# Memory attention of a two-block layer: fp32 products for scores and output, or three rounded products each

## The chip, the cores and the metric

The kernel runs on one core of one Trainium2 chip. Its time is the device time of one execution in microseconds (us), the median over several runs. The engines are named as in the profile: PE (TensorE matmuls), PEld (TensorE weight loads), DVE (VectorE), ACT (ScalarE), POOL (GpSimd) and SP (which issues most transfers).

## The reference, cut to what matters

Two transformer blocks run one after the other on 1024 tokens of width 1024. The change concerns one part of the first block: attention of the tokens over 256 memory rows.

```python
S, D_MODEL, N_MEM, XA_HEADS, XA_HEAD_DIM = 1024, 1024, 256, 4, 256

def cross_attn(h, mem_n, wq, wkv, wo):
    B, S, _ = h.shape
    q = (h @ wq).reshape(B, S, XA_HEADS, XA_HEAD_DIM)
    k, v = jnp.split(mem_n @ wkv, 2, axis=-1)
    k = k.reshape(B, N_MEM, XA_HEADS, XA_HEAD_DIM)
    v = v.reshape(B, N_MEM, XA_HEADS, XA_HEAD_DIM)
    s = jnp.einsum('bshd,bmhd->bhsm', q, k).astype(jnp.float32) * (XA_HEAD_DIM ** -0.5)
    p = jax.nn.softmax(s, axis=-1).astype(v.dtype)
    o = jnp.einsum('bhsm,bmhd->bshd', p, v).reshape(B, S, D_MODEL)
    return o @ wo
...
    x = x + cross_attn(rmsnorm(x, xa_norm_g[l]), mem_n, xa_wq[l], xa_wkv[l], xa_wo[l])
```

## The kernel before

**How products are made.** Nearly every projection is a sum of three products of rounded operands (`float32r`): high part by high part, high by low and low by high, where the low part is the value less its rounded part. `dot3` (L1232 to L1234) issues them, one matmul of 128x512 each. Three such matmuls are called a group here. A tile of a projection (128 output features by 1024 tokens) is 16 groups; `gemm_tile` issues it and calls `among(s)` after group `s`, so that other work of PE stands between groups. The attention's own products (L1527 for the scores, L1547 for the output) are fp32 matmuls of fp32 tiles.

**How the memory attention is laid out.** A loop over `w` from 0 to 4, written alike for PE, ACT and DVE, makes windows of 32 steps. In window `w` below 4, PE makes the two query tiles of head `w` (16 groups each, one per step, into the PSUM tiles `gp[0]` and `gp[1]`), and between them does head `w-1`. Window 4 has no query tiles; PE makes early groups of the next projection there (`XO_STEPS` says how many by which step), and head 3. A head is two rounds, one for each half of the tokens, in steps 0 to 15 and 16 to 31. A round goes through these links, each of which waits for the one ahead of it:

- PE scores (`xa_scores_of`, L1527) into the PSUM tile `pa`, which also takes the round's output, so the round before must have been copied out (`xa_y`);
- DVE maximum (L3230, L3232), ACT four exponentials (L2314), DVE division by the sum (L3236, L3240): the probabilities;
- PE eight transposes of them into `pb` (`xa_turn`, L1538), ACT copy to SBUF (L2321, `xa_pt`);
- PE output (`xa_out_of`, L1547) into `pa`, ACT two copies to `yt` (L2326, `xa_y`).

`xa_at(w)` sets the steps of the round at which PE issues scores, transposes and output: 1, 10 and 13 (in window 4: 1, 11 and 14). ACT copies a finished query tile out of PSUM with `evac` (L2086), at steps 16 and 32 of its own list.

**What follows.** The output projection (tiles `T_XO` and on) needs the high part of each row block of `yt` (`hi_y` on ACT, L2288) and its low part (`lo_part` on DVE, L2985). `XO_HIGH` and `XO_LOW` place six of the eight blocks in windows 3 and 4; the last two, and `last_groups` on PE that waits for them, come after window 4. POOL splits each weight tile into a high part (L1017) and a low part (L1026) ahead of its use. Each engine works through its list in order.

Of the kernel before, what the change touches and what calls it, by code (L numbers as in the profile page):

```python
# [252 lines left out]
def build(nc, w_stream, x_t, mem_t, positions, vecs, rows, small_w, pool_w, consts, x_spill, c_rows, out):  # L253
    ctx = ExitStack()
    with ctx:
# [13 lines left out]
        wlo = [sb(f"w_lo{i}", [P, KT, P], F32R) for i in range(2)]  # L269
        const = sb("const", [P, CONST_COLS])  # L270
# [4 lines left out]
        small_hl = sb("small_hl", [P, KT, 2 * N_SMALL], F32R)  # L275
        tiny = sb("tiny", [P, 16, 64])
# [9 lines left out]

        w_ex = sb("w_ex", [P, KT, P], F32R)
# [269 lines left out]
        xa_turned, xa_pt, xa_out, xa_y = sem("xa_turned"), sem("xa_pt"), sem("xa_out"), sem("xa_y")  # L557

# [5 lines left out]
        ff_conv, ff_gate, ff_prod = sem("ff_conv"), sem("ff_gate"), sem("ff_prod")  # L564
# [83 lines left out]
        fx_v = sem("fx_v")  # L648
# [4 lines left out]
        fx_rstd, fx_wide, fx_recip = sem("fx_rstd"), sem("fx_wide"), sem("fx_recip")  # L653
        out_ready = sem("out_ready")
# [43 lines left out]
        def xa_at(w):  # L698

            late = 1 if w == XA_HEADS else 0  # L700
            return 1, 10 + late, 13 + late
# [307 lines left out]
        def _(pool):  # L1009
# [86 lines left out]
            pool.wait_ge(xa_probs, 2 * XA_HEADS - 1)  # L1096
# [130 lines left out]
        def _(pe):  # L1227
# [289 lines left out]
            def xa_scores_of(g, f):  # L1517
                u = 2 * g + f
                if u:

                    pe.wait_ge(xa_y, u)
                else:
                    pe.wait_ge(mem_v, 2)
                pe.wait_ge(tile_out, EV_XQ + 2 * g + 2)
                for q in range(4):
                    for j in range(2):
                        last = mm(pa[:, q * N_MEM:(q + 1) * N_MEM], ck(yt[:, 2 * g + j, :], 4 * f + q),  # L1527
                                  Nf[:, (2 * g + j) * N_MEM:(2 * g + j + 1) * N_MEM], start=(j == 0), stop=(j == 1))
                last.then_inc(xa_scores, 1)

            def xa_turn(g, f):
# [3 lines left out]
                pe.wait_ge(xa_pt, u) if u else pe.wait_ge(mem_v, 2)  # L1535
# [6 lines left out]
            def xa_out_of(g, f):  # L1542
                pe.wait_ge(xa_pt, 2 * g + f + 1)
                for d in range(2):
                    for b in range(2):
                        at = 2 * S + b * D + g * XA_DH + d * P
                        last = mm(pa[:, d * HALF:(d + 1) * HALF], Nf[:, at:at + P], H[:, 3, b * HALF:(b + 1) * HALF],  # L1547
                                  start=(b == 0), stop=(b == 1))
# [2667 lines left out]
```

## Time and profile before

| What | us |
|---|---|
| median of 3 runs (2736.22 to 2737.35) | 2737.21 |
| the profiled execution: its own time | 2744.05 |
| the profiled execution: its span | 2742.3 |
| PE busy in the span | 2676.1 (98%) |
| DVE, ACT, POOL busy | 1574.6, 1116.6, 1037.1 |
| from the start of window 1 to the first scores of window 4 | 115.30 |
| from there to `last_groups` after window 4 | 34.61 |

PE is busy nearly all the time, so a microsecond of PE work counts where PE has other work waiting, and a wait of PE counts in full. The change touches the two stretches in the last rows, and a few steps of window 0 ahead of them.

### The profile page before, as it was taken

What the parts mean: (1) busy time and instruction counts of PE and PEld (TensorE: products, weight loads), DVE (VectorE), ACT (ScalarE), POOL (GpSimd) and SP (SyncE); (2) the same over time, 40 slices, a digit from 0 to 9 for tenths busy, and PEclk for the clock granted to TensorE, in tenths of its full rate; (3) what the DMA queues carried; (4) which work ended last, traced back from release to release, by engine and by line L of the source; (5) the groups of instructions that cost most, each with busy time, mean ns of one, the idle gap of its engine ahead of it and who ended that gap; (6) DMA issues with size and microseconds to landing.
All of it is one profiled execution on the core that took longest, in us unless ns stands there. A gap on an engine that the chain in (4) does not pass through costs nothing.

```text
span 2742.3 us, 35066 instructions
## 1 busy us (share of the span) xinstructions
PE 2676.1 (98%) x13530; PEld 2181.4 (80%) x13530; DVE 1574.6 (57%) x2292; ACT 1116.6 (41%) x1730; POOL 1037.1 (38%) x589
## 2 busy tenths in 40 slices
PE   8999999999999999999999999999998999999998
PEld 6888788777788888778778888888876788888886
DVE  7344643136656565789756666666445455555555
ACT  5332222234444444434445554554434333333442
POOL 4333343224777777100031222222445233333335
PEclk9999999999999999999999999999998999999999
DMA  4012231002222222843422221222122011111114
GB/s 153 32 39 77 101 108 54 23 31 101 77 79 84 79 84 77 307 162 112 154 73 73 73 73 53 67 67 69 52 106 85 31 39 39 39 39 40 41 52 164
DMA packets 116031, 220.03 MB, mean 80 GB/s; under 512 B 32048, under 2 KB 61904, under 8 KB 115744
## 3 DMA queue, kind: packets, MB, share of 16 engines
q1 hardware_dynamic: 109232, 195.78, 21.4%
q10 hardware_dynamic: 6192, 20.18, 1.9%
q8 instruction: 108, 1.77, 0.3%
q0 software_dynamic: 448, 1.88, 0.2%
q14 instruction: 51, 0.42, 0.0%
HBM read 183.14 MB, written 34.67 MB: 79 GB/s over the span
## 4 chain that ended last, share of the span: by engine, by line
PE 86%; DVE 7%; issue 2%; ACT 2%; DMA 2%; POOL 1%; SPq 0%; ACTq 0%; DVEq 0%; POOLq 0%
PE gemm L1232 20%; PE gemm L1233 20%; PE gemm L1234 20%; PE small L1972 2%; PE small L1414 2%; PE small L1232 1%; PE small L1960 1%; PE small L1233 1%; PE small L1234 1%; PE small L1815 1%; PE gemm L1355 1%; PE gemm L1359 1%; PE gemm L1358 1%; PE small L1527 1%; PE small L1547 1%
## 5 line engine op out<-in xcount | busy, mean ns | idle before, releaser
L1232 PE MATMUL gemm<-h_hi,w_hi 128*128 128x512 f32 x2120 | 890.2, 420 | 22.9 <-DVE h_lo L3019 8.8
L1233 PE MATMUL gemm<-h_lo,w_hi 128*128 128x512 f32 x2164 | 858.5, 397 | 0.0
L1234 PE MATMUL gemm<-h_hi,w_lo 128*128 128x512 f32 x1944 | 771.4, 397 | 0.0
L1017 POOL TENSOR_TENSOR w_hi<-w_raw,unit_col 128x1024 fp32r<-128x1024 f32 x110 | 216.3, 1966 | 1006.5 <-PE gemm L1234 912.4
L1232 PEld LDWEIGHTS gemm<-h_hi,w_hi 128*128 128x128 f32 x2120 | 401.9, 190 | 105.8 <-issue 11.6
L1233 PEld LDWEIGHTS gemm<-h_lo,w_hi 128*128 128x128 f32 x2164 | 410.9, 190 | 76.0 <-issue 2.9
L1234 PEld LDWEIGHTS gemm<-h_hi,w_lo 128*128 128x128 f32 x1944 | 367.4, 189 | 88.7
L1026 POOL TENSOR_TENSOR w_lo<-w_raw,w_hi 128x1024 fp32r<-128x1024 f32 x94 | 244.1, 2597 | 12.0 <-DVE w_lo L3178 4.9
L1193 POOL TENSOR_TENSOR w_hi<-w_raw,unit_col 128x1024 fp32r<-128x1024 f32 x32 | 60.6, 1894 | 317.1 <-PE gemm L1234 317.1
L3971 DVE SCALAR_TENSOR_TENSOR xres<-small,rstd_cols,xres 128x128 f32<-128x128 f32 x64 | 22.4, 351 | 159.7 <-PE small L1234 159.2
L2838 ACT ACTIVATE xres<-xres,stat 128x128 f32<-128x128 f32 (+3 forms) x64 | 49.7, 777 | 151.6 <-DVE stat L3977 151.1
L3359 DVE SCALAR_TENSOR_TENSOR small<-norm,vec,small 128x1024 f32<-128x1024 f32 x84 | 106.0, 1285 | 1.5
L2932 ACT ACTIVATE xres<-small 128x512 f32<-128x512 f32 (+2 forms) x96 | 47.0, 490 | 108.2 <-PE small L1960 107.5
L1972 PEld LDWEIGHTS small<-xres 128*128 128x128 f32 x576 | 74.4, 192 | 5.8
L1195 POOL TENSOR_TENSOR w_lo<-w_raw,w_hi 128x1024 fp32r<-128x1024 f32 x32 | 76.7, 2397 | 2.5
L1972 PE MATMUL small<-xres 128*128 128x128 f32 x576 | 74.8, 275 | 0.0
L3230 DVE TENSOR_REDUCE stat<-small 128x4 f32<-128x1024 f32 x8 | 9.8, 1225 | 106.2 <-PE small L1527 106.2
L3330 DVE TENSOR_TENSOR tiny<-gemm,tiny 128x512 f32<-128x512 f32 x22 | 15.2, 691 | 91.5 <-PE gemm L1234 91.5
L2746 ACT ACTIVATE v_new<-small,gdn_cols 128x128 f32<-128x128 f32 x64 | 23.5, 367 | 108.5 <-PE small L1740 108.5
L1185 POOL TENSOR_TENSOR w_raw<-w_raw,vec 128x1024 f32<-128x1024 f32 x32 | 66.3, 2073 | 2.8 <-DMA w_raw<-w_stream 2.8
L2460 ACT ACTIVATE small<-norm,vec 128x1024 f32<-128x1024 f32 x42 | 50.8, 1210 | 36.4 <-DVE norm L3340 20.5
L1960 PEld LDWEIGHTS small<-const,xres 128*128 128x128 f32 x288 | 33.9, 141 | 30.0 <-ACT xres L2932 13.3
(682 smaller groups left out, 5635.2 us busy)
## 6 DMA issues: line engine op xcount, KB each, us to landing
w_raw<-w_stream SPq DMA_DIRECT2D x170, 512.0 KB, 3.5
act_spill<-taps SPq DMA_DIRECT2D x22, 512.0 KB, 2.9
x_spill<-xres ACTq DMA_DIRECT2D x16, 512.0 KB, 2.7
h_hi_f<-w_stream SPq DMA_DIRECT2D x14, 512.0 KB, 4.6
v_gate<-w_stream SPq DMA_DIRECT2D x11, 512.0 KB, 4.1
v_val<-w_stream SPq DMA_DIRECT2D x11, 512.0 KB, 3.4
norm<-w_stream SPq DMA_DIRECT2D x11, 512.0 KB, 4.2
xres<-x_t SPq DMA_DIRECT2D x8, 512.0 KB, 8.4
```

Source lines behind the costliest of these rows:

```text
L1017: nc.gpsimd.tensor_tensor(whi[d][:, :, :], raw[s][:, :, :], unit, ALU.mult).then_inc(w_hi_done, 1)
L1026: nc.gpsimd.tensor_tensor(wlo[d][:, :, :], raw[s][:, :, :], whi[d][:, :, :].bitcast(F32), ALU.subtract).then_inc(w_split, 1)
L1185: nc.gpsimd.tensor_tensor(raw[s][:, :, :], raw[s][:, :, :], gain.broadcast_to([P, KT, P]), ALU.mult).then_inc(w_gained, 1)
L1193: nc.gpsimd.tensor_tensor(whi[s][:, :, :], raw[s][:, :, :], unit, ALU.mult).then_inc(w_hi_done, 1)
L1195: nc.gpsimd.tensor_tensor(wlo[s][:, :, :], raw[s][:, :, :], whi[s][:, :, :].bitcast(F32), ALU.subtract).then_inc(w_split, 1)
L1232: mm(dst, w_hi, a_hi, start=first, stop=False, skip_group_check=onto)
L1233: mm(dst, w_hi, a_lo, start=False, stop=False, skip_group_check=onto)
L1234: return mm(dst, w_lo, a_hi, start=False, stop=last, skip_group_check=onto)
L1414: last = nc.tensor.transpose(ck(dst, n), ck(src, n), ident)
L1960: last = nc.tensor.transpose(ck(pb, b - 4 * r), X4(3 + q % 2)[:, b * P:(b + 1) * P], ident)
L1972: last = mm(ck(pb, 4 + q % 4), ck(X4(0), b), ck(X4(5), b), start=(b == 0), stop=(b == q))
L3359: ins = V.scalar_tensor_tensor(c, Nf[:, v * FP + n:v * FP + n + S], vc("ff_w", 2 * PAIRS * n + q), c, ALU.mult, ALU.add)
```

## The change

Scores and outputs are made by `dot3`: three matmuls of rounded operands for each fp32 matmul. For that, each operand gets a high and a low part:

- **Keys.** ACT copies them from PSUM into `KEYS` (the spare weight buffer `w_ex` and the tile `tiny`) where they went to `norm` before; in window 0 ACT rounds them into `norm` (two copies) and DVE subtracts (two).
- **Values.** ACT's copy now rounds; DVE subtracts into `yt[6:8]` (two). As the last queries will need `yt[6:8]`, ACT copies half of them to `w_ex` in window 2.
- **Queries.** ACT's `evac` rounds. DVE makes the low part from PSUM (`low_query`): the head's first tile whole, at step 19 of its window; its second tile in two halves at step 0 of the next window. A PSUM tile is refilled only after that (`query_lo`).
- **Probabilities.** ACT's copy of the transposed ones rounds; DVE subtracts into `PROBS_LO` (128x1024), between transposes and output (`probs_lo`).

`xa_at` moves the scores from step 1 to 2 and the output from 13 to 15 (14 to 15 in window 4). POOL's split into the buffer `W_XO` waits for all scores, where it waited for the probabilities of the seventh round, as that buffer lies in `head[0:2]`, which now holds the low queries. Some semaphores are reused under other names.

```diff
         def xa_at(w):
 
             late = 1 if w == XA_HEADS else 0
-            return 1, 10 + late, 13 + late
+            return 2, 10 + late, 15
...
-            pool.wait_ge(xa_probs, 2 * XA_HEADS - 1)
+            pool.wait_ge(xa_scores, 2 * XA_HEADS)
             split_slot(T_XO + 2, 0, T_XO // 2 + 2, W_XO)
...
                     pe.wait_ge(mem_v, 2)
+                    pe.wait_ge(*values_lo(2))
                 pe.wait_ge(tile_out, EV_XQ + 2 * g + 2)
+                pe.wait_ge(query_lo, 3 * g + 2 + f)
                 for q in range(4):
                     for j in range(2):
-                        last = mm(pa[:, q * N_MEM:(q + 1) * N_MEM], ck(yt[:, 2 * g + j, :], 4 * f + q),
-                                  Nf[:, (2 * g + j) * N_MEM:(2 * g + j + 1) * N_MEM], start=(j == 0), stop=(j == 1))
+                        m, n = 2 * g + j, 4 * f + q
+                        last = dot3(pa[:, q * N_MEM:(q + 1) * N_MEM], ck(yt_r[:, m, :], n), ck(H_r[:, j, :], n),
+                                    N_r[:, m // 4, m % 4 * N_MEM:(m % 4 + 1) * N_MEM], key_tile(KEYS_LO, m), j == 0, j == 1)
...
                 pe.wait_ge(xa_pt, 2 * g + f + 1)
+                pe.wait_ge(probs_lo, 2 * g + f + 1)
...
-                        last = mm(pa[:, d * HALF:(d + 1) * HALF], Nf[:, at:at + P], H[:, 3, b * HALF:(b + 1) * HALF],
-                                  start=(b == 0), stop=(b == 1))
+                        low, n = (V_LO[b], 2 * g + d) if g < XA_HEADS // 2 else (V_MOVED[b], 2 * g + d - XA_HEADS)
+                        at = slice(b * HALF, (b + 1) * HALF)
+                        last = dot3(pa[:, d * HALF:(d + 1) * HALF], ck(N_r[:, 2 + b, :], 2 * g + d), ck(low, n),
+                                    H_r[:, 3, at], PROBS_LO[:, at], b == 0, b == 1)
...
+                        if w:
+                            pe.wait_ge(query_lo, 3 * w - 2 + 2 * j)
...
                 else:
+                    pe.wait_ge(query_lo, 3 * XA_HEADS)
                     for s in range(32):
...
-                        evac(T_XQ + 2 * h + j, 0, yt[:, 2 * h + j, :], (T_XQ + j) % 2)
+                        evac(T_XQ + 2 * h + j, 0, yt_r[:, 2 * h + j, :], (T_XQ + j) % 2)
+                    if w == 0 and s == 2:
+                        act.wait_ge(tile_out, EV_MEM + KT)
+                        for i in range(2):
+                            A(N_r[:, i, :], KEYS[i], ACT.Copy).then_inc(key_hi, 1)
...
+                    if w == 2 and s == 20:
+                        act.wait_ge(xa_scores, XA_HEADS)
+                        for b in range(2):
+                            act.wait_ge(*values_lo(b + 1))
+                            A(V_MOVED[b], V_LO[b][:, HALF:].bitcast(F32), ACT.Copy).then_inc(values_moved.sem, 1)
...
+            def low_query(h, j, cols):
+
+                dve.wait_ge(tile_out, EV_XQ + 2 * h + j + 1)
+                if h and j == 0:
+                    dve.wait_ge(xa_scores, 2 * h)
+                V.tensor_tensor(H_r[:, j, cols], gp[(T_XQ + j) % 2][:, cols], yt_r[:, 2 * h + j, cols].bitcast(F32),
+                                ALU.subtract).then_inc(query_lo, 1)
+
             for w in range(XA_HEADS + 1):
                 for s in range(32):
+                    if w == 0 and s == 6:
+                        for i in range(2):
+                            dve.wait_ge(key_hi, i + 1)
+                            V.tensor_tensor(KEYS_LO[i], KEYS[i], N_r[:, i, :].bitcast(F32), ALU.subtract).then_inc(key_lo, 1)
+                    if w and s == 0:
+                        low_query(w - 1, 1, half(0))
+                        low_query(w - 1, 1, half(1))
+                    if w < XA_HEADS and s == 19:
+                        low_query(w, 0, slice(0, S))
+                    if w == 0 and s == 19:
+                        for b in range(2):
+                            dve.wait_ge(mem_v, b + 1)
+                            V.tensor_tensor(V_LO[b], ps[b][:, :], N_r[:, 2 + b, :].bitcast(F32), ALU.subtract).then_inc(values_lo.sem, 1)
+                    if w and s % 16 == xa_at(w)[1]:
+                        dve.wait_ge(xa_pt, 2 * (w - 1) + s // 16 + 1)
...
+                        V.tensor_tensor(PROBS_LO, pb, H_r[:, 3, :].bitcast(F32), ALU.subtract).then_inc(probs_lo, 1)
                     if (w, s) in XO_LOW:
```

The lists of the engines show where that puts things. On PE, at the end of window 3 and the start of window 4, the list before has two groups between head 2's last output (`small<-head,norm`) and the first early group, which is the last row here:

```order
L1547 MATMUL small<-head,norm 128x512 x3
L1232 MATMUL gemm<-h_hi,w_hi 128x512
L1233 MATMUL gemm<-h_lo,w_hi 128x512
L1234 MATMUL gemm<-h_hi,w_lo 128x512
L1232 MATMUL gemm<-h_hi,w_hi 128x512
L1233 MATMUL gemm<-h_lo,w_hi 128x512
L1234 MATMUL gemm<-h_hi,w_lo 128x512
L1232 MATMUL gemm<-h_hi,w_hi 128x512 [waits h_lo_done,tile_out,w_split]
```

Now (lines 21 further down in the changed file) the early groups follow the output at once and wait for `query_lo`, and the scores come behind two of them:

```order
L1253 MATMUL small<-head_r,norm_r 128x512
L1254 MATMUL small<-const_r,norm_r 128x512
L1255 MATMUL small<-head_r,w_ex 128x512
L1253 MATMUL gemm<-h_hi,w_hi 128x512 [waits tile_out,h_lo_done,w_split,query_lo]
L1254 MATMUL gemm<-h_lo,w_hi 128x512
L1255 MATMUL gemm<-h_hi,w_lo 128x512
L1253 MATMUL gemm<-h_hi,w_hi 128x512 [waits h_lo_done]
L1254 MATMUL gemm<-h_lo,w_hi 128x512
L1255 MATMUL gemm<-h_hi,w_lo 128x512
L1253 MATMUL small<-norm_r,yt_r 128x256 [waits query_lo,tile_out,xa_y]
```

The output moved from two groups ahead of a query tile's end to behind its last group; the same holds at the end of the windows 1 and 2, where the next query tile follows.

On DVE, the second round of window 3 stood so before: maximum, division (RECIPROCAL and the `head<-head,stat` product), and then the low parts of `yt` (`h_lo<-yt,h_hi`), ahead of window 4's maximum:

```order
L3230 TENSOR_REDUCE stat<-small 128x4 [waits xa_scores]
L3232 SCALAR_TENSOR_TENSOR stat<-stat,rstd_cols 128x4 [waits dve_step]
L3236 RECIPROCAL stat<-stat 128x4 [waits xa_exp]
L3240 TENSOR_TENSOR head<-head,stat 128x1024 [waits dve_step]
L2985 TENSOR_TENSOR h_lo<-yt,h_hi 128x1024 [waits h_hi_done] x4
L3230 TENSOR_REDUCE stat<-small 128x4 [waits xa_scores]
```

Now the low query (`head_r<-gemm,yt_r`) and one of those low parts stand between maximum and division, and the low probabilities (`const_r<-small,head_r`) behind two more:

```order
L3298 TENSOR_REDUCE stat<-small 128x4 [waits xa_scores]
L3300 SCALAR_TENSOR_TENSOR stat<-stat,rstd_cols 128x4 [waits dve_step]
L3268 TENSOR_TENSOR head_r<-gemm,yt_r 128x1024 [waits xa_scores,tile_out]
L3027 TENSOR_TENSOR h_lo<-yt,h_hi 128x1024 [waits h_hi_done]
L3304 RECIPROCAL stat<-stat 128x4 [waits xa_exp]
L3308 TENSOR_TENSOR head<-head,stat 128x1024 [waits dve_step]
L3027 TENSOR_TENSOR h_lo<-yt,h_hi 128x1024 [waits h_hi_done] x2
L3290 TENSOR_TENSOR const_r<-small,head_r 128x1024 [waits xa_out,xa_pt]
L3027 TENSOR_TENSOR h_lo<-yt,h_hi 128x1024 [waits h_hi_done]
L3268 TENSOR_TENSOR head_r<-gemm,yt_r 128x512 [waits tile_out] x2
```

The division's step follows the scores' step (it is `xa_at(w)[0] + 3`), so it moved from step 20 to step 21, where the first entry of `XO_LOW` stands ahead of it.

## Rows read from the trace of the kernel before

**Rows 1.** The page: the span, and the chain that ended last by engine.

```profile
span 2742.3 us, 35066 instructions
...
PE 86%; DVE 7%; issue 2%; ACT 2%; DMA 2%; POOL 1%; SPq 0%; ACTq 0%; DVEq 0%; POOLq 0%
```

**Rows 2.** Busy times, window 1's start to window 4's scores: PE, PEld, DVE, ACT, POOL, clock, DMA.

```profile
448.83:564.13 115.30, 115.30 (x488) 87.17 (x486) 21.37 (x28) 38.89 (x79) 26.59 (x13) 1.00 0.08 28
```

**Rows 3.** Timeline of PE, window 1: start, duration; output, group, scores, group.

```profile
463.01 3.59 PE L1547 MATMUL small<-head,norm 128*128 128x512 f32 x8
...
466.67 0.40 PE L1233 MATMUL gemm<-h_lo,w_hi 128*128 128x512 f32 x1
...
469.24 3.61 PE L1527 MATMUL small<-norm,yt 128*128 128x256 f32 x16
...
472.92 0.40 PE L1233 MATMUL gemm<-h_lo,w_hi 128*128 128x512 f32 x1
```

**Rows 4.** Timeline of PE: first and last of 96 rounded 128x256 matmuls (memory projection).

```profile
410.13 0.29 PE L1232 MATMUL gemm<-mem_hi,w_hi 128*128 128x256 f32 x1
...
421.36 0.28 PE L1234 MATMUL gemm<-mem_hi,w_lo 128*128 128x256 f32 x1
```

**Rows 5.** Timeline of DVE: the first maximum, with DVE's idle time ahead of it.

```profile
454.00 1.23 DVE L3230 TENSOR_REDUCE stat<-small 128x4 f32<-128x1024 f32 x1 [18.01 <-PE small L1527]
```

**Rows 6.** Timeline of ACT: a query tile's copy behind an output's copies.

```profile
543.97 1.03 ACT L2086 ACTIVATE yt<-gemm 128x1024 f32<-128x1024 f32 x1 [0.31 <-PE gemm L1234]
```

**Rows 7.** Groups by line, DVE: 128x512 with one PSUM operand (busy us, mean ns).

```profile
L3330 DVE TENSOR_TENSOR tiny<-gemm,tiny 128x512 f32<-128x512 f32 x22 | 15.2, 691 | 91.5 <-PE gemm L1234 91.5
```

**Rows 8.** Timelines of PE, ACT and DVE: the last round, from scores to `last_groups`.

```profile
580.21 3.72 PE L1527 MATMUL small<-norm,yt 128*128 128x256 f32 x16 [0.48 <-ACT yt L2326]
...
587.51 0.20 ACT L2314 ACTIVATION_READ_ACCUMULATOR head<-small,stat,rstd_cols 128x1 f32 x1
...
587.96 1.22 DVE L3240 TENSOR_TENSOR head<-head,stat 128x1024 f32<-128x1024 f32 x1
...
589.24 1.09 PE L1538 MATMUL small<-const,head 128*128 128x128 f32 x8 [0.42 <-DVE head L3240]
...
591.45 3.70 PE L1547 MATMUL small<-head,norm 128*128 128x512 f32 x8 [0.41 <-ACT head L2321]
...
595.18 1.09 ACT L2326 ACTIVATE yt<-small 128x512 f32<-128x512 f32 x2 [3.79 <-PE small L1547]
596.36 2.01 ACT L2288 ACTIVATE h_hi<-yt 128x1024 fp32r<-128x1024 f32 x2
...
597.46 2.36 DVE L2985 TENSOR_TENSOR h_lo<-yt,h_hi 128x1024 fp32r<-128x1024 f32 x2 [8.27 <-ACT h_hi L2288]
...
598.74 0.50 PE L1232 MATMUL gemm<-h_hi,w_hi 128*128 128x512 f32 x1 [0.80 <-DVE h_lo L2985]
```

**Rows 9.** Timelines of POOL and DVE: two operations side by side, and POOL's low split.

```profile
392.93 1.90 POOL L1017 TENSOR_TENSOR w_hi<-w_raw,unit_col 128x1024 fp32r<-128x1024 f32 x1 [0.93 <-PE gemm L1234]
393.00 2.91 DVE L3178 TENSOR_TENSOR w_lo<-w_raw,w_hi 128x1024 fp32r<-128x1024 f32 x1
...
575.10 2.35 POOL L1026 TENSOR_TENSOR w_lo<-w_raw,w_hi 128x1024 fp32r<-128x1024 f32 x1
```

**Rows 10.** Timeline of PE: three of its waits, in brackets (us).

```profile
683.95 0.48 PE L1232 MATMUL gemm<-h_hi,w_lo 128*128 128x512 f32 x1 [3.36 <-issue]
...
699.34 0.47 PE L1232 MATMUL gemm<-t_hi,pair_ex 128*128 128x512 f32 x1 [2.55 <-issue]
...
2136.56 0.48 PE L1960 MATMUL small<-const,xres 128*128 128x128 f32 x1 [3.14 <-DVE xres L3992]
```

**Rows 11.** Busy times just behind those waits; the third number from the right is the clock.

```profile
684.00:690.00 6.00, 6.00 (x19) 4.74 (x20) 5.90 (x8) 4.55 (x8) 3.92 (x3) 0.72 0.63 240
698.00:704.00 6.00, 4.66 (x20) 3.84 (x21) 3.14 (x5) 3.04 (x6) 5.48 (x5) 1.00 0.11 25
2136.00:2144.00 8.00, 7.44 (x24) 6.15 (x25) 3.33 (x8) 3.10 (x5) 2.27 (x2) 0.59 0.20 66
```

More of the change, by code:

```diff
@@ L269, in build @@
         wlo = [sb(f"w_lo{i}", [P, KT, P], F32R) for i in range(2)]
+        with nc.sbuf_tensor("const_r", [P, CONST_COLS], F32R) as const_r:
+            pass
         const = sb("const", [P, CONST_COLS])
@@ L275, in build @@
         small_hl = sb("small_hl", [P, KT, 2 * N_SMALL], F32R)
+        with nc.sbuf_tensor("tiny_r", [P, 16, 64], F32R) as tiny_r:
+            pass
         tiny = sb("tiny", [P, 16, 64])
@@ L285, in build @@
         sum_w = sb("sum_w", [P, KT, 2])
+        with nc.sbuf_tensor("w_ex_f", [P, KT, P], F32) as w_ex_f:
+            pass
         w_ex = sb("w_ex", [P, KT, P], F32R)
@@ L431, in build, with key_tile @@
         Nf = N[:, :, :].rearrange("p k s -> p (k s)")
+        KEYS = [ap.rearrange("p a c -> p (a c)") for ap in (w_ex_f[:, :, :], tiny[:, :, :])]
+        KEYS_LO = [ap.rearrange("p a c -> p (a c)") for ap in (w_ex[:, :, :], tiny_r[:, :, :])]
+        V_LO = [yt_r[:, 6 + b, :] for b in range(2)]
+        V_MOVED = [KEYS_LO[0][:, b * HALF:(b + 1) * HALF] for b in range(2)]
+        PROBS_LO = const_r[:, CONST_AT["dmat"]:CONST_AT["dmat"] + S]
+        def key_tile(halves, m):
+            return halves[m // 4][:, m % 4 * N_MEM:(m % 4 + 1) * N_MEM]
         def X4(i):
@@ L557, in build @@
         xa_turned, xa_pt, xa_out, xa_y = sem("xa_turned"), sem("xa_pt"), sem("xa_out"), sem("xa_y")
+        key_hi, key_lo, query_lo, probs_lo = sem("key_hi"), sem("key_lo"), sem("query_lo"), sem("probs_lo")
+        values_moved, values_lo = Again(key_hi, 2), Again(key_lo, 2)
         x_kept = sem("x_kept")
@@ L647, in build @@
         fx_turned, fx_sq, fx_root, fx_qk = sem("fx_turned"), sem("fx_sq"), sem("fx_root"), sem("fx_qk")
-        fx_v = sem("fx_v")
+        fx_v = Again(query_lo, 3 * XA_HEADS)
         share_mm, share_added = sem("share_mm"), sem("share_added")
@@ L652, in build @@
         fx_turn, fx_pt, fx_o, fx_y = sem("fx_turn"), sem("fx_pt"), sem("fx_o"), sem("fx_y")
-        fx_rstd, fx_wide, fx_recip = sem("fx_rstd"), sem("fx_wide"), sem("fx_recip")
-        out_ready = sem("out_ready")
+        fx_rstd, fx_wide, fx_recip = sem("fx_rstd"), sem("fx_wide"), Again(key_hi, 4)
+        out_ready = Again(key_lo, 4)
         RET, GDN, FOX = RET_HEADS, GDN_HEADS, FOX_HEADS
@@ L1533, in xa_turn @@
                 pe.wait_ge(xa_probs, u + 1)
-                pe.wait_ge(xa_pt, u) if u else pe.wait_ge(mem_v, 2)
+                if u:
+                    pe.wait_ge(xa_pt, u)
+                    pe.wait_ge(probs_lo, u)
                 for b in range(2):
@@ L1966, in fox_out @@
                 if q == 0:
-                    pe.wait_ge(fx_v, g + 1)
+                    pe.wait_ge(*fx_v(g + 1))
                 if q % 4 == 0 and (g or q):
@@ L2276, in _ @@
                 else:
-                    dst = Nf[:, m * N_MEM:(m + 1) * N_MEM] if m < KT else \
+                    dst = key_tile(KEYS, m) if m < KT else \
                         H[:, 2:4, :].rearrange("p a (k m) -> p (a k) m", m=N_MEM)[:, m - KT, :]
@@ L2301, in _ @@
                             act.wait_ge(mem_turned, b + 1)
-                            A(N[:, 2 + b, :], ps[b][:, :], ACT.Copy).then_inc(mem_v, 1)
+                            A(N_r[:, 2 + b, :], ps[b][:, :], ACT.Copy).then_inc(mem_v, 1)
+                    if w == 2 and s == 20:
[3 more added lines that the diff above has]
+                            A(V_MOVED[b], V_LO[b][:, HALF:].bitcast(F32), ACT.Copy).then_inc(values_moved.sem, 1)
                     if (w, s) in XO_HIGH:
@@ L2320, in _ @@
                             act.wait_ge(xa_out, u)
-                        A(H[:, 3, :], pb, ACT.Copy).then_inc(xa_pt, 1)
+                        A(H_r[:, 3, :], pb, ACT.Copy).then_inc(xa_pt, 1)
                     if s % 16 == xa_at(w)[2]:
@@ L2457, in tap2 @@
                 elif p:
-                    act.wait_ge(ff_gate, p) if v == 0 else act.wait_ge(ff_prod, p)
+                    act.wait_ge(*ff_gate(p)) if v == 0 else act.wait_ge(ff_prod, p)
                 q = 2 * p + v
@@ L2466, in gate @@
                     act.wait_ge(act_stored[p % 2], 16 * (p // 2))
-                A(taps[:, 2 * (p % 2), :], tap_sum(p, 0), ACT.Silu).then_inc(ff_gate, 1)
+                A(taps[:, 2 * (p % 2), :], tap_sum(p, 0), ACT.Silu).then_inc(ff_gate.sem, 1)
             def down_w_high(n, part):
@@ L2942, in _ @@
                 if k < OUT_POOL:
-                    act.wait_ge(out_ready, k + 1)
+                    act.wait_ge(*out_ready(k + 1))
                 else:
@@ L3367, in product @@
                 settle()
-                dve.wait_ge(ff_gate, p + 1)
+                dve.wait_ge(*ff_gate(p + 1))
                 gate = taps[:, 2 * (p % 2), :]
```

15 lines of the change are left out of this document (9 added, 6 removed).

## The prediction

> **What bounds the kernel now.** I read the page first: PE carries 86% of the chain that ended last [rows 1]. An average over stages doesn't say what holds in these windows, so I read the busy times from window 1's start to window 4's scores next: PE is busy for 115.30 of 115.30 us at full clock [rows 2]. There, each microsecond of PE work that goes is gained, and each wait that comes is lost. In window 4 PE has only 24 early groups beside the rounds, and the round's chain sets the end; the timelines of the last round show its links [rows 8].
>
> **PE's work.** What counts is the distance from start to start, since the recorded durations overlap. From the second matmul of one group to the scores there are 11 rounded 128x512 matmuls in 469.24 - 466.67 = 2.57 us, so 0.2333 each and 0.70 a group [rows 3]. In the same rows a round's scores take 472.92 - 469.24 - 0.23 = 3.45, and its output 466.67 - 463.01 - 0.23 = 3.43.
>
> The new outputs are 12 matmuls of the form that takes 0.2333: 2.80. The new scores are 24 rounded 128x256 ones, which these windows don't show, but the memory projection does: from the first to the last of 96 are 421.36 - 410.13 = 11.23, so 0.118 each [rows 4], 24 of them 2.84. A round saves 0.61 + 0.63 = 1.24; its transposes stay. Six rounds lie in windows 1 to 3, where PE is the bound: **-7.4**. The two of window 4 are on a chain and are counted with it below.
>
> The Trainium skill has a rule that speaks against this ("TensorE: Matmul & The Clock Gate", Part 3, on what overlaps and what doesn't): weight loads run beside matmuls only where their row groups differ. Here every matmul takes all rows, so none would overlap. The 96 matmuls [rows 4] had a load each and still came 0.118 apart, so I count no loads; what it would make of the time is the last rival.
>
> **Window 0.** Keys, values and the first query get their low parts there: two ACT copies, and on DVE four subtractions of 128x512 (0.69 with a PSUM operand [rows 7]) to 128x1024 (1.22, the division of the same size [rows 8]), and one for the query; at most 5 x 1.22 = 6.1. What hides them is DVE's idle time, 18.01 us ahead of the first maximum [rows 5]. Without that cover they would delay the first scores by up to 6.1; I count 0. POOL may hold a few: beside its 1.90 a DVE operation took 2.91 [rows 9], 1.7 more than 1.22, and even four of those fit. The first scores also need half of the second query's low part, 0.69 after its copy (1.03 [rows 6]), while PE has three groups (2.1) ahead of them now; hidden.
>
> **Starts of windows 2 and 3.** The output now is the last thing of a window, so ACT's list at the turn reads: two copies of the output (1.09 for both [rows 8]), then the query tile's copy (1.03 [rows 6]), and then DVE has half of the low query to make (0.69 [rows 7]). With 0.03 to 0.05 for each handover that is 2.95 after the output's end, and PE has three groups, 2.1, before the scores. Late next are the scores: 0.85 each time, **+1.7**. Behind the scores PE's list holds the query tiles, so all of it waits. Below: 0, if the copies go ahead in another order; above: 1.2, with the 0.31 that ACT waited between them [rows 6].
>
> **Window 3, second round.** `hi_y` and `lo_part` of the first finished row block were behind the division and now are ahead of it on DVE. From the end of the scores before: exponentials done after 3.78 (587.71 - 583.93), division started at 4.03, transposes at 5.31 [rows 8]. Now ACT makes `hi_y` behind the exponentials (1.0, half of 2.01 for two), DVE's `lo_part` follows (1.18, half of 2.36), and then the division, 1.22 [rows 8]: transposes at about 3.78 + 1.0 + 1.18 + 0.25 + 1.22 + handovers 0.1 = 7.5. Eight groups, 5.6, stand between scores and transposes on PE, which then waits: **+1.9**. Below: 0, if `hi_y` had been made before the exponentials.
>
> **Window 4, start.** PE's first early group waits for both halves of the last low query. After the last output: 1.09 + 1.03 + 2 x 0.69 + 0.1 = 3.6, and PE's list has nothing else to offer: **+3.6**. Before, two groups and the last query tile's end covered those copies. Below: 2.9, if one half is made beside the copies. So up to the scores of window 4 I get -7.4 + 1.7 + 1.9 + 3.6 = **-0.2**: the saving is spent on waits.
>
> **Window 4, rounds.** In the first, scores and output are shorter by 1.24, and a new link of 1.22, the low probabilities, comes in between transposes and output: 0. In the second, five early groups (3.5) now stand between transposes and output, where there was one, since four were behind the output. Output could start 2.21 + 1.22 = 3.4 after the transposes' start (591.45 - 589.24 [rows 8] and the new link) and starts at 0.87 + 3.5 = 4.37 instead; 4.37 - 2.21 - 1.24 = **+0.9**. POOL's split into `W_XO` waits for all scores now, so it runs just then: 1.90 and 2.35 [rows 9]. The division of the last probabilities has two SBUF operands and may wait for its second half, or run as slowly as the 2.91 there. Bounds 0 to 1.7; I take **+0.4**, as most of the split is over when the division is ready, 3.8 after the scores' end.
>
> The Trainium skill says of this pair ("SBUF — State Buffer", SBUF: two separate sides) that their shared port pair is an exclusive lock and the loser is blocked for the whole instruction. The longer DVE operation in [rows 9] agrees with it; by the rule the term could be the whole remainder of the split, which is inside the bounds.
>
> Sum so far: -0.2 + 0.9 + 0.4 = **+1.1**.
>
> **The clock.** Two idle stretches of PE are new: 3.6 at window 4's start, and the one from the last output to `last_groups`, 598.74 - 595.15 = 3.59 [rows 8], which four groups filled before but for 0.80. After an idle time of 3.36 the granted clock was 0.72 over the next 6 us; after 3.14 it was 0.59 over 8 us; after 2.55 it stayed 1.00 [rows 10, 11]. A mean between 0.5 and 1 says that PE ran part of that stretch at 1.2 GHz in place of 2.4. Lost: 6 x 0.28 = 1.7, 7.44 x 0.41 = 3.0, and 0. The new ones are longer than all three; I take the mean, 1.6 each, since how long a fall lasts differs so much: **+3.2**, bounds 0 and 6.
>
> Total +1.1 + 3.2 = **+4.3**. The profiled execution took 2744.05 in all (span 2742.3), the median of the runs is 2737.21; I carry the difference over to the median: **2741.5**.
>
> **The rivals.**
> - *The clock doesn't fall, or hardly:* all else as above, +1.1, 2738.3. For it: the 2.55 stretch, and that a wait need not sit as I place it. Against: two of three stretches fell, both shorter than the new ones.
> - *Slower: both falls are as long as the one at 2136 us:* the same two places, 3.0 each, +1.1 + 6.0, 2744.3. It decides from 2742.7 on, that is when the two falls together cost over 4.4. For it: what runs after the second stretch is a tile's groups without a break, as after [rows 10]. A third fall, behind window 3's wait of 1.9, would give 2746; that wait is shorter than the 2.55 which left the clock alone.
> - *Faster: the copies and low parts don't stand in PE's way:* then 8 x 1.24 = 9.9 remain, 2727.3. For it: DVE and ACT are busy for 21 and 39 of 115 us [rows 2]. Against: it is not their load but their place in the list; each wait above is a sum of operations that can only follow one another.
> - *Weight loads don't overlap:* a load is 87.17 / 486 = 0.18 [rows 2]; scores 24 x 0.30 = 7.2, outputs 12 x 0.41 = 5.0, so 5.3 more a round, some +42, 2779. That is the time by the Trainium skill's rule on row groups above. Against it stand the 96 matmuls.
>
> **How the numbers follow.** Forecast (falls of about 1.6 each) 0.43; no fall 0.20; long falls 0.30; waits hidden 0.04; no overlap 0.01; a wait that I have not seen, slower, 0.02. Faster or slower by over 0.2%, which is 5.5 us and about what can be told from no change here, means below 2731.7 or above 2742.7. Faster holds the hidden waits, 0.04. Slower holds the long falls, the last two and a little of the others, 0.35. The rest, 0.61, is the same. The range runs from 2737.5 (no fall, and the 0.85s and the port's 0.4 partly hidden) to 2746 (long falls and the third one).
>
> **What would show it.** Right: rounded 128x256 matmuls 0.118 apart in the scores, a round's scores 2.84; PE idle some 0.85 before the scores of windows 2 and 3, some 1.9 before the transposes of window 3's second round, 3.5 before the first early group and before `last_groups`; from window 1's start to window 4's scores again 115 us; a clock under 1.00 behind the two long ones. Wrong: matmuls of 0.3 in the scores; windows 1 to 3 at some 108 us; waits elsewhere, above all at the output for the low probabilities in windows 1 to 3, where I see none; the clock at 1.00 all through.

## The result and the profile after

The changed kernel takes 2742.61 us (median of 22 runs), the kernel before 2736.12 (22 runs): ratio 1.0022, 95% interval 1.0015 to 1.0028, so some 6 us (4 to 8) slower. The 2742.61 lies inside the range; the forecast was 2741.5.

Each kernel also has one profiled execution. That of the kernel before took 2744.05, that of the changed one 2737.47, the other way round from the medians, so the two spans say nothing of the change. What can be compared is the stretch from the first scores to the last groups. Page of the changed kernel, span and chain, beside [rows 1]:

```profile
span 2735.7 us, 35306 instructions
...
PE 83%; DVE 8%; ACT 3%; issue 2%; DMA 2%; POOL 1%; SPq 0%; ACTq 0%; DVEq 0%; POOLq 0%
```

Changed kernel, timeline of PE in window 1: output, group, scores, group, beside [rows 3].

```profile
463.93 0.39 PE L1253 MATMUL small<-head_r,norm_r 128*128 128x512 f32 x1
...
466.71 0.39 PE L1253 MATMUL gemm<-h_hi,w_hi 128*128 128x512 f32 x1
...
468.81 0.28 PE L1253 MATMUL small<-norm_r,yt_r 128*128 128x256 f32 x1
...
471.68 0.39 PE L1253 MATMUL gemm<-h_hi,w_hi 128*128 128x512 f32 x1
```

The output takes 466.71 - 463.93 = 2.78 and the scores 471.68 - 468.81 = 2.87, where I had 2.80 and 2.84. So PE got its work cheaper, as worked out. By the rule on row groups that I weighed (the Trainium skill, "TensorE: Matmul & The Clock Gate", Part 3), the 24 matmuls of the scores, all on full rows and each with a load, would by my estimate have taken 7.2; this trace disagrees with it.

Changed kernel, timeline of PE again, its longer waits from window 2 to the last groups, and the wait that follows them (wait in brackets; a second one of 0.81 stands before window 3's scores):

```profile
487.51 0.35 PE L1253 MATMUL small<-norm_r,yt_r 128*128 128x256 f32 x1 [0.81 <-DVE head_r L3268]
...
552.08 0.66 PE L1564 MATMUL small<-const,head 128*128 128x128 f32 x4 [1.80 <-DVE head L3308]
...
559.04 0.39 PE L1255 MATMUL small<-head_r,w_ex 128*128 128x512 f32 x1
562.85 0.79 PE L1253 MATMUL gemm<-h_hi,w_hi 128*128 128x512 f32 x1 [3.42 <-DVE head_r L3268]
563.44 0.63 PE L1254 MATMUL gemm<-h_lo,w_hi 128*128 128x512 f32 x1
...
565.58 0.34 PE L1253 MATMUL small<-norm_r,yt_r 128*128 128x256 f32 x1
...
577.55 0.47 PE L1253 MATMUL small<-head_r,norm_r 128*128 128x512 f32 x1 [1.07 <-DVE const_r L3290]
...
581.73 0.39 PE L1253 MATMUL small<-norm_r,yt_r 128*128 128x256 f32 x1 [0.49 <-ACT yt L2368]
590.68 0.55 PE L1564 MATMUL small<-const,head 128*128 128x128 f32 x3 [0.96 <-DVE head L3308]
...
601.63 0.50 PE L1253 MATMUL gemm<-h_hi,w_hi 128*128 128x512 f32 x1 [3.58 <-DVE h_lo L3027]
...
686.76 0.47 PE L1253 MATMUL gemm<-h_hi,w_lo 128*128 128x512 f32 x1 [3.25 <-issue]
```

Two of 0.81, one of 1.80, one of 3.42: 6.84 us of waits stand where there were none, against 7.4 us of work saved. Busy times of the same kernel, from the first scores to those of window 4, then around the two long waits (columns as in [rows 2]; the clock is a share of full speed), and last the end of the wait of 3.42 and the two groups behind it:

```profile
451.02:565.58 114.56, 107.72 (x551) 89.64 (x551) 37.48 (x45) 39.22 (x81) 28.18 (x14) 0.99 0.10 33
560.00:568.00 8.00, 5.15 (x26) 4.57 (x27) 2.42 (x3) 3.36 (x5) 1.07 (x1) 0.79 0.17 66
598.00:606.00 8.00, 4.42 (x20) 3.54 (x20) 3.59 (x3) 3.09 (x4) 0.00 (x0) 1.00 0.00 0
562.00:562.85 0.85, 0.00 (x0) 0.00 (x1) 0.85 (x3) 0.85 (x2) 0.00 (x0) 0.66 0.30 77
562.85:565.58 2.73, 2.73 (x7) 2.15 (x8) 1.08 (x1) 0.51 (x1) 0.00 (x0) 0.50 0.41 168
```

PE is busy for 107.72 of 114.56 us, where it had no gap before. Around the end of the 3.42 the granted clock was 0.79 over 8 us. Part of this fall lay inside the wait, where it costs nothing; what it cost shows in the two groups behind, which took 565.58 - 562.85 = 2.73 in place of 1.40, so 1.3 was lost. Behind the 3.58 the clock stayed at 1.00 in this execution.

The sum by stages: the first scores start one group (0.70) later in the program than before, so 0.70 is added to each stretch. To window 4's scores 114.56 + 0.70 against 113.90 (450.23 to 564.13 before): +1.36. To the last round's scores 581.73 - 565.58 = 16.15 against 16.08: +0.07. To the last groups 19.90 against 18.53: +1.37. Together **+2.8**, of which some 1.3 is the clock. Behind the last groups nothing changed: to the next long wait of PE it is 686.76 - 601.63 = 85.13, and 683.95 - 598.74 = 85.21 before [rows 8, 10].

### The profile page after: what moved, and what is told of

Its sections match the earlier page's. It is cut to its first block, busy times and chain, and to the rows that moved or that the text cites. A ratio compares the mean times of both kernels' runs of the same rounds, so it can differ in the third digit from the quotient of the medians.

```text
span 2735.7 us, 35306 instructions
## 1 busy us (share of the span) xinstructions
PE 2661.6 (97%) x13626; PEld 2181.1 (80%) x13626; DVE 1597.1 (58%) x2316; ACT 1119.6 (41%) x1734; POOL 1039.7 (38%) x589
## 4 chain that ended last, share of the span: by engine, by line
PE 83%; DVE 8%; ACT 3%; issue 2%; DMA 2%; POOL 1%; SPq 0%; ACTq 0%; DVEq 0%; POOLq 0%
PE gemm L1253 20%; PE gemm L1254 19%; PE gemm L1255 19%; PE small L2005 2%; PE small L1435 2%; PE small L1253 2%; PE small L1255 2%; PE small L1254 2%; PE small L1993 1%; PE small L1848 1%; PE gemm L1376 1%; PE gemm L1380 1%; PE gemm L1379 1%; DVE xres L3520 1%; PE small L1835 1%
## 5 line engine op out<-in xcount | busy, mean ns | idle before, releaser
L1047 POOL TENSOR_TENSOR w_lo<-w_raw,w_hi 128x1024 fp32r<-128x1024 f32 x94 | 244.8, 2604 | 11.9 <-DVE w_lo L3220 4.9
L1216 POOL TENSOR_TENSOR w_lo<-w_raw,w_hi 128x1024 fp32r<-128x1024 f32 x32 | 76.8, 2399 | 2.5
L1196 POOL TENSOR_TENSOR w_lo<-w_raw,w_hi 128x1024 fp32r<-128x1024 f32 x2 | 4.8, 2404 | 129.9 <-ACT w_hi L2633 129.9
```

Source lines behind the costliest of these rows:

```text
L1047: nc.gpsimd.tensor_tensor(wlo[d][:, :, :], raw[s][:, :, :], whi[d][:, :, :].bitcast(F32), ALU.subtract).then_inc(w_split, 1)
L1216: nc.gpsimd.tensor_tensor(wlo[s][:, :, :], raw[s][:, :, :], whi[s][:, :, :].bitcast(F32), ALU.subtract).then_inc(w_split, 1)
```

## The experiments

For each kernel that was timed there is the ratio to the kernel before, and from its profile the **stretch**: first scores to last groups (plus the 0.70) less 148.51, that of the kernel before. The stretch reads a single link to a tenth; the ratios carry some 2 to 3 us of noise, as clock falls elsewhere in the program come and go from run to run (the last experiment shows some).

**Window 4's start loosened.**

```diff
-                    pe.wait_ge(query_lo, 3 * XA_HEADS)
+                    pe.wait_ge(query_lo, 3 * XA_HEADS - 2)
                     for s in range(32):
                         for i in range(xo_groups(s - 1), xo_groups(s)):
+                            if i == XO_EARLY // 2:
+                                pe.wait_ge(query_lo, 3 * XA_HEADS)
                             early_group(T_XO, HXO, i, KT - 2, EV_XQ + KT - 1)
```

> Only the wait at window 4's start is loosened: the early groups of the first tile wait for the low part of the head's first query tile, which is done by then, and only the thirteenth early group waits for both halves of the second. The waits theory: the 3.42 us without PE work before the first early group go; two groups (1.4 us) follow the last output at once, and the scores wait some 1.5 us for half of the low query, so that window 4's scores start about 3.2 us sooner after the last output (6.3 us before), the clock stays at 1.00 there, and the rest of the chain is unchanged: 2739 to 2740, some 3 us under the changed kernel. The rival, that another link binds window 4 anyway (the copies of the output, POOL's split): scores start sooner, the wait for the low probabilities or the division grows by as much, and the time stays at 2742.

Measured: 2739.41, ratio 1.0009 (0.9999 to 1.0019); stretch -0.34, so 3.1 us less than in the changed kernel. Timeline of PE in this kernel, window 4's scores, which now follow two groups, the last groups, and the next long wait:

```profile
562.15 0.35 PE L1253 MATMUL small<-norm_r,yt_r 128*128 128x256 f32 x1 [1.52 <-DVE head_r L3270]
...
598.25 0.79 PE L1253 MATMUL gemm<-h_hi,w_hi 128*128 128x512 f32 x1 [3.58 <-DVE h_lo L3029]
...
684.99 0.76 PE L1253 MATMUL gemm<-h_hi,w_lo 128*128 128x512 f32 x1 [3.36 <-issue]
```

Its busy times around both, as above:

```profile
560.00:568.00 8.00, 6.48 (x40) 5.52 (x39) 4.95 (x6) 4.41 (x9) 0.91 (x1) 1.00 0.19 66
598.00:606.00 8.00, 7.75 (x27) 6.21 (x28) 4.08 (x5) 1.03 (x1) 0.30 (x1) 0.79 0.01 2
```

The wait of 3.42 was in good part one of the list, not of the data: 1.52 is left of it, its clock fall is gone, and nothing behind it grew. The rival (another link binds) falls. Here the clock fell behind the 3.58 ahead of the last groups (0.79 over 8 us), which it had not in the changed kernel's profile. It lies outside the stretch and cost some 1.5: to the next long wait it is 684.99 - 598.25 = 86.74, against 85.2 without a fall.

**The long waits filled, not shortened.** Four groups whose result nobody reads go into each. In window 4 they wait for no more than their operands need.

```diff
+                    pe.wait_ge(query_lo, 3 * XA_HEADS - 2)
...
+                    for i in range(4):
+                        dot3(gp[0][:, 0:HALF], whi[0][:, 0, :], wlo[0][:, 0, :], hhi[:, 0, 0:HALF], hlo[:, 0, 0:HALF], True, True)
                     pe.wait_ge(query_lo, 3 * XA_HEADS)
...
+            for i in range(4):
+                dot3(pb[:, 0:HALF], whi[0][:, 0, :], wlo[0][:, 0, :], hhi[:, 0, 0:HALF], hlo[:, 0, 0:HALF], True, True)
             for m in range(KT):
                 t = T_XO + m
```

> Nothing is made shorter: four groups of matmuls whose result is thrown away (2.8 us) are put into each of the two long idle stretches of PE, at window 4's start and ahead of the last groups. The chain of waits stays as it is. The clock theory (falls behind these two stretches cost 1.6 us each on average): the granted clock is 1.00 behind both, and the time comes down to 2738.5 to 2739.5. The rival, that the clock behind these stretches has little part in the time at the median, and what the waits do not explain is lost elsewhere: the time stays within 1 us of 2742.6, or grows by what the thrown away groups overrun.

Measured: 2741.25, ratio 1.0016 (1.0008 to 1.0025); stretch +1.50, 1.3 less than in the changed kernel. Busy times around the two places:

```profile
560.00:568.00 8.00, 7.38 (x44) 6.21 (x43) 3.07 (x4) 3.33 (x5) 1.07 (x1) 1.00 0.20 66
598.00:606.00 8.00, 7.21 (x32) 5.51 (x31) 4.57 (x5) 2.96 (x3) 0.00 (x0) 1.00 0.01 2
```

With the chain as it was and PE kept at work, neither fall is there. At window 4's start all five profiles that kept a wait of 2.44 to 3.42 have a fall and this one has none, so that fall comes from the idle time; it cost 1.3 us in this stretch, and the +1.50 that is left is the waits less the work saved. Ahead of the last groups this one profile shows less, as the changed kernel's had no fall there either. The median came down by 0.0006, or 1.6 us, less than the 3 to 4 I expected: the ratio says +4.4 (2.2 to 6.8) where the stretch says +1.5. That I can't settle; see below.

**Low part behind the division in window 3.**

```diff
-        XO_LOW = XO_HIGH[0:4] + [(XA_HEADS, 2), (XA_HEADS, 3)]
+        XO_LOW = [(XA_HEADS - 1, 22)] + XO_HIGH[1:4] + [(XA_HEADS, 2), (XA_HEADS, 3)]
```

> Only the first low part of a row block in window 3 is moved behind the division on DVE (from step 20 to step 22). The waits theory: the 1.80 us of PE before the transposes of window 3's second round go, and everything behind comes as much sooner: some 1.8 us under the changed kernel, 2740.8. The rival, that the wait only moves (the low probabilities, which stand behind the low parts on DVE, come later and the output waits instead): the wait shows up at the output of that round, and the time stays at 2742.6.

Measured: 2741.59, ratio 1.0014 (1.0003 to 1.0024); stretch +2.42. Timeline of PE: transposes and output of that round without a wait, window 4's first early group 1.85 sooner (562.85 in the changed kernel), and the scores of its two rounds; under it, the busy times behind that group.

```profile
550.11 1.04 PE L1564 MATMUL small<-const,head 128*128 128x128 f32 x8
...
554.58 0.47 PE L1253 MATMUL small<-head_r,norm_r 128*128 128x512 f32 x1
...
561.00 0.80 PE L1253 MATMUL gemm<-h_hi,w_hi 128*128 128x512 f32 x1 [3.41 <-DVE head_r L3268]
...
563.73 0.41 PE L1253 MATMUL small<-norm_r,yt_r 128*128 128x256 f32 x1
...
581.33 0.39 PE L1253 MATMUL small<-norm_r,yt_r 128*128 128x256 f32 x1 [0.49 <-ACT yt L2368]
```

```profile
560.00:568.00 8.00, 7.00 (x30) 6.42 (x31) 2.08 (x3) 1.52 (x2) 0.00 (x0) 0.57 0.22 66
```

The 1.80 is gone and did not move to the output. But behind the same wait of 3.41 the clock now was 0.57 over 8 us. The two groups took 2.73 again, and from window 4's scores to the last round's it was 581.33 - 563.73 = 17.60 in place of 16.15. So 1.45 more was lost, 2.8 in all, and that ate up most of the gain. A gain of this size is not visible in the time while a fall of varying length stands behind it.

**Outputs one step earlier.**

```diff
-            return 2, 10 + late, 15
+            return 2, 10 + late, 14
```

> Only the outputs are put one step earlier (14 instead of 15), so that a group stands behind each output at a window's end, and in window 4 one group instead of five ahead of the last output and four behind it. The waits theory: the two waits of 0.81 us before the scores of windows 2 and 3 fall to 0.1 to 0.2; at window 4's start the idle stretch falls from 3.42 to some 2.7; the last output starts some 0.9 us sooner after the transposes, behind a wait of some 1.7, and ahead of the last groups only some 0.8 us are idle, so the second long stretch is gone: 1.3 + 0.7 + 0.9 and the second clock fall, 2738 to 2739.5. The rival, that the output now waits for the low probabilities in every round (one group less hides them): waits of 0.3 to 0.7 at six outputs, and a time of 2742 or more.

Measured: 2737.78, ratio 1.0003 (0.9993 to 1.0013); stretch +0.54, 2.3 less. Timeline of PE:

```profile
561.65 0.74 PE L1253 MATMUL gemm<-h_hi,w_hi 128*128 128x512 f32 x1 [2.72 <-DVE head_r L3268]
...
593.34 0.48 PE L1253 MATMUL small<-head_r,norm_r 128*128 128x512 f32 x1 [1.77 <-DVE const_r L3290]
...
599.97 0.50 PE L1253 MATMUL gemm<-h_hi,w_hi 128*128 128x512 f32 x1 [0.79 <-DVE h_lo L3027]
```

As expected: no idle time is marked any more before the scores of windows 2 and 3 (they start some 0.2 late: 18.02 us after the scores ahead of them, where it is 17.8 inside a window), none came at the outputs of windows 1 to 3, and of the 3.58 only 0.79 is left.

**All three, and POOL's split behind the last probabilities.** The three diffs above, and:

```diff
-            pool.wait_ge(xa_scores, 2 * XA_HEADS)
+            pool.wait_ge(xa_probs, 2 * XA_HEADS)
```

> The three moves together (loosened wait at window 4's start, first low part of window 3 behind the division, outputs one step earlier), and POOL's split into the spare buffer waits for the eighth probabilities instead of the eighth scores. The waits theory: what is left of PE's waits up to the scores of window 4 is some 0.9 us there, so the saving of 7.4 us in windows 1 to 3 comes through, and no idle stretch of PE over 2 us is left between window 1 and the last groups, so the clock stays at 1.00: about 9 us under the changed kernel, 2733 to 2734.5, which is under the kernel before (2737). The rival, that the moves take the same wait away twice (one step earlier and loosened both act at window 4's start) or that the chain of window 4 is bound by copies: 2736 to 2738, no better than before.

Measured: 2732.80, ratio 0.9983 (0.9973 to 0.9993): 0.17% faster than the kernel before. Stretch -4.57. Its waits up to window 4's scores:

```profile
553.25 0.47 PE L1253 MATMUL small<-head_r,norm_r 128*128 128x512 f32 x1 [0.63 <-issue]
...
559.19 0.36 PE L1253 MATMUL small<-norm_r,yt_r 128*128 128x256 f32 x1 [0.81 <-DVE head_r L3270]
```

and from the first scores to the last groups its busy times:

```profile
450.86:594.10 143.24, 136.54 (x704) 112.53 (x703) 49.50 (x58) 49.94 (x105) 32.45 (x16) 1.00 0.10 30
```

The clock is 1.00 throughout, and the work saved comes through. The 0.63 is new: three low parts of `yt` now stand between division and low probabilities on DVE, and with the output one step earlier PE arrives first.

**The other low parts behind the low probabilities.** The kernel above, with

```diff
-        XO_LOW = [(XA_HEADS - 1, 22)] + XO_HIGH[1:4] + [(XA_HEADS, 2), (XA_HEADS, 3)]
+        XO_LOW = [(XA_HEADS - 1, s) for s in (22, 27, 28, 29)] + [(XA_HEADS, 2), (XA_HEADS, 3)]
```

> The kernel with the three moves, in which PE waited 0.63 us before the output of window 3's second round; here the second and third low part of a row block in window 3 are also moved, behind the low probabilities (steps 27 and 28, the fourth to 29). If those low parts, which stood ahead of the low probabilities on DVE, made that output late: the 0.63 goes, the wait before window 4's scores stays at 0.8, and the last groups come 0.6 sooner after the first scores (142.6 in place of 143.2); 2732 in time, which can't be told from the three moves alone. If the output waited for something else (it is marked with no releaser): 0.63 stays.

Measured: 2730.98, ratio 0.9976 (0.9967 to 0.9985), the best of all. Stretch -5.59, so 1.0 less, 0.4 more than expected. The timeline of PE marks no idle time between the first scores and these of window 4:

```profile
558.23 0.36 PE L1253 MATMUL small<-norm_r,yt_r 128*128 128x256 f32 x1 [0.81 <-DVE head_r L3270]
```

**One half alone.** Scores as in the changed kernel; output in fp32, values and probabilities without low parts, steps as before:

```diff
-            return 2, 10 + late, 15
+            return 2, 10 + late, 13 + late
...
-                pe.wait_ge(probs_lo, 2 * g + f + 1)
...
-                        last = dot3(pa[:, d * HALF:(d + 1) * HALF], ck(N_r[:, 2 + b, :], 2 * g + d), ck(low, n),
-                                    H_r[:, 3, at], PROBS_LO[:, at], b == 0, b == 1)
+                        last = mm(pa[:, d * HALF:(d + 1) * HALF], Nf[:, at:at + P], H[:, 3, b * HALF:(b + 1) * HALF],
+                                  start=(b == 0), stop=(b == 1))
```

> One half of the change alone: scores as three rounded products, output in fp32 again, with no low parts of probabilities and values, and its steps as before (13, in window 4 14). The waits theory: windows 1 to 3 save 6 x 0.61 = 3.7 us; with two groups behind each output the waits before the scores of windows 2 and 3 are gone; the 1.8 in window 3's second round stays; at window 4's start PE is idle for some 2.5 us, and a clock fall there may cost up to 1.7; window 4's chain lacks the low probabilities (1.2 a round) and has four groups behind its last output, so only 0.8 us are idle ahead of the last groups. Together within 1.5 us of the kernel before, some 2737 to 2739, though the half left out saves as much PE work as the half kept. The rival, that PE's work sets the time and each half brings its part: half of the change's effect, about 2740.

Measured: 2742.02, ratio 1.0013 (1.0003 to 1.0022), slower than I expected. Its waits and its clock are the expected ones (PE's timeline, then busy times):

```profile
554.74 0.44 PE L1562 MATMUL small<-const,head 128*128 128x128 f32 x2 [1.79 <-DVE head L3288]
...
565.20 0.50 PE L1252 MATMUL gemm<-h_hi,w_hi 128*128 128x512 f32 x1 [2.44 <-DVE head_r L3257]
...
602.07 0.50 PE L1252 MATMUL gemm<-h_hi,w_hi 128*128 128x512 f32 x1 [0.80 <-DVE h_lo L3016]
```

```profile
564.00:572.00 8.00, 6.80 (x35) 6.35 (x36) 5.03 (x4) 1.72 (x2) 3.13 (x2) 0.79 0.24 66
```

The stretch is +1.90, some 1.4 of it the clock: from window 4's scores (566.70) to their transposes (576.53) it is 9.83 us, in the changed kernel 573.99 - 565.58 = 8.41. So this half's saving (3.7 us by the sum) is spent on waits too, at the same two places. The ratio would fit the rival as well (+3.6 us, 0.8 to 6.0); it is the waits in the stretch that speak against it.

**POOL's split alone moved,** by the diff shown above for it.

> Only POOL's split into the spare buffer is moved, from the eighth scores to the eighth probabilities. In the changed kernel the scaling of the last maximum on DVE (128x4) took 0.70 us and ended as POOL's first operation did, where it took 0.16 to 0.17 in other rounds, and PE waited 0.96 us before the last transposes in place of 0.42. If POOL holds DVE there: 0.16 to 0.17 and 0.42 again, the last groups 0.54 sooner after the eighth scores; too little for the time. If the 0.70 is the scaling's own (another address): unchanged.

Changed kernel, timelines of DVE and POOL in the last round:

```profile
586.12 0.70 DVE L3300 SCALAR_TENSOR_TENSOR stat<-stat,rstd_cols 128x4 f32<-128x4 f32 x1
...
589.40 1.22 DVE L3308 TENSOR_TENSOR head<-head,stat 128x1024 f32<-128x1024 f32 x1
```

```profile
584.91 1.90 POOL L1038 TENSOR_TENSOR w_hi<-w_raw,unit_col 128x1024 fp32r<-128x1024 f32 x1 [23.84 <-PE small L1255]
586.88 2.39 POOL L1047 TENSOR_TENSOR w_lo<-w_raw,w_hi 128x1024 fp32r<-128x1024 f32 x1
```

With the split moved, DVE's scaling, and PE's wait before the last transposes:

```profile
587.49 0.16 DVE L3300 SCALAR_TENSOR_TENSOR stat<-stat,rstd_cols 128x4 f32<-128x4 f32 x1
```

```profile
591.51 1.09 PE L1564 MATMUL small<-const,head 128*128 128x128 f32 x8 [0.41 <-DVE head L3308]
```

From the last scores to the last groups: 602.44 - 583.06 = 19.38 against 19.90. POOL it was, for 0.52. The single run took 2747.38; in its profile both long waits had a fall behind them. At window 4's start the clock was 0.62 over 8 us and 0.91 over the next 4, and from window 4's scores to the last round's it took 583.06 - 565.61 = 17.45 in place of 16.15; behind the last groups it was 0.80 over 8 us.

**The kernel before, once more.**

> The kernel before, once more. If falls of the clock outside the changed windows are what made its first profiled execution long (2744.05 against a median of 2737), they lie at other places now, and the wait of 3.14 us at 2136 us is not there; windows 1 to 4 read as before, at a clock of 1.00.

It took 2736.09, with a stretch of 148.47 at a clock of 1.00 (148.51 the first time), no wait of 3.14 at 2136 us and no fall there. At 698 to 704, where the clock had been 1.00 [rows 11], it was 0.72, and at 684 to 690 0.50 against 0.72:

```profile
698.00:704.00 6.00, 3.45 (x11) 2.57 (x10) 1.90 (x3) 3.54 (x6) 3.94 (x4) 0.72 0.00 0
684.00:690.00 6.00, 5.69 (x14) 4.48 (x15) 5.90 (x8) 4.56 (x9) 3.55 (x3) 0.50 0.68 251
```

So at these two waits one and the same program has its falls at the same places, not at others as I expected, but not at each of them each time, nor for the same time. The stretch without falls repeats to 0.04. The 8 us between the two executions arise between 2050 and 2146 us: an operation of DVE starts at 2049.48 and 2049.45, one further down at 2145.83 and 2137.50. Both have a fall there, of different length (first time, then second), and the first has that of [rows 11] at 2136 as well:

```profile
2050.00:2080.00 30.00, 23.14 (x93) 20.26 (x94) 17.98 (x16) 7.67 (x8) 19.05 (x9) 0.60 0.31 123
2050.00:2080.00 30.00, 23.14 (x107) 20.01 (x107) 19.64 (x17) 8.74 (x9) 20.64 (x10) 0.72 0.33 129
```

## Why the prediction was right

Step by step, in the order of the sum:

- *PE's work, -7.4:* shown. The pace of scores and outputs in the changed kernel is within 0.03 of what [rows 3, 4] gave. (2.57 / 11 is 0.2336, not 0.2333; nothing hangs on it.)
- *Window 0, 0:* shown. On DVE the additions ended at 443.6 and the first scores came without a wait, though one subtraction took 2.92 us.
- *Windows 2 and 3, 0.85 each:* 0.81, and gone with the output a step earlier. *Window 3, 1.9:* 1.80, and gone with the low part behind the division. *Window 4's start, 3.6:* 3.42, and more than half gone with the loosened wait. All three as argued from the lists.
- *Window 4's rounds, 0 and 0.9 + 0.4:* 0.07 and 1.37. The 0.4 had the right size (0.52) and the wrong place. It was not the division, which started at 589.40, behind POOL's second operation (586.88 + 2.39 = 589.27), but the little scaling of the maximum ahead of the exponentials, which ended with POOL's first one (584.91 + 1.90 = 586.81). The rule I had drawn on (the Trainium skill, "SBUF — State Buffer", SBUF: two separate sides: the loser of the shared port pair is blocked for the whole instruction) fits that: 128x4 elements took 0.70 us for 0.16.
- *The clock, 3.2 with bounds 0 and 6:* the mechanism is shown at window 4's start by the filled waits, and the size was about right. There the three profiles that kept the wait of 3.4 lost 1.3, 2.8 and 2.6 (the changed kernel, and those with the low part or POOL's split moved). Ahead of the last groups four profiles kept 3.58; one had no fall, and three lost some 1.5 each (85.2 us to the next long wait without a fall; 86.74, 86.65 and 86.65 with one). The means are 2.2 and 1.1, together 3.3 for the 3.2, from few executions. One argument did not hold: that the 2.55 of [rows 10, 11] leaves the clock alone held for that execution only. Behind the same wait it was 0.72 the second time, and a wait of 2.44 had a fall too. A third fall, behind window 3's 1.80, was not seen all the same.
- *The sum, +4.3:* the waits less the work saved, without a fall, are the +1.50 of the filled kernel, for the 1.1 of the sum; with 3.3 for the clock that makes 4.8, inside the 4 to 8 measured. Part of the hit was luck: the +4.3 was added to a median of three runs, 2737.21, and the kernel before then took 2736.12, so the forecast of 2741.5 missed the 2742.61 by 1.1, while its +4.3 missed the +6.5 between the medians by 2.2. And between no change (chance 0.61) and slower (0.35) the sum could not tell: the border was 0.2%, and the ratio says 0.22% slower.

The rival that ended faster, waits hidden, is false as the change stands, but true of the program: with a handful of lines in the lists changed, it is 0.24% faster than before. Of its 9.9 us, 5.6 arrive; 0.81, 1.07 and 1.76 of wait are still in window 4.

**What stays open.** In the changed kernel the ratio (some 6 us) is 3.2 above the stretch of its one profile, which had the cheapest of the three falls at window 4's start and none ahead of the last groups; with the mean falls above, 1.2 of it is left, and that lies inside the interval. In the kernel with filled waits the ratio is 2.9 above the stretch, which lies outside the interval. In the one with rounded scores alone it is 1.7 above, inside it; there some 0.5 lies outside the stretches altogether, as the time is 1.8 to 3.0 us longer than the span of the instructions in its runs, and 1.7 to 1.9 in those of the other kernels. In the five others the ratio is within 3 us of the stretch either way, the falls behind the last groups not counted. Whether the filled kernel has more falls elsewhere or this is just noise was not separated.

## What to carry to other kernels

Cheaper work on the bounding engine was worth nothing here until the list around it was set anew: the extra operand parts were cheap and off the critical engine, but some stood ahead of something PE needed. Ask of each added operation what is queued behind it, put the low part of the operand needed later behind what is needed now, and let an engine wait for the part of a buffer that it uses, not for all. When gains of 1 to 3 us are tried one by one, compare a stretch of the trace and not the total, and remove the long waits first, as a clock fall behind one can hide what another edit gains.

## What had not been expected of the hardware

A wait of 3.41 or 3.42 us at the same place was followed by a fall that cost 1.3 us in one execution and 2.8 and 2.6 in two others; one of 3.58 by none or by one that cost 1.5. Shorter ones, 2.72 and 2.44, had a fall behind them too (0.79 over 8 us each). Behind the waits of 1.52 to 1.80 in these windows the clock was 1.00. A fall can begin while PE still waits (0.66 over the last 0.85 us of the 3.42), so a mean clock around the end of a wait overstates what it cost: 8 x 0.21 = 1.7 for the 1.3 above. And an operation on 512 elements can wait half a microsecond for GpSimd.
